# Projecting q, k and v in natural token order and making the residue order afterwards

### What does this kernel compute?

```python
h = rms_norm(x, norm1_g)
proj = h @ w_in                      # 1024 -> q|k|v (768 each) | z (2*768) | gates (2*1024)
q, k, v, z, g_a, g_b = split(proj)
q = rope(rms_norm(q per head, q_norm_g), positions)
k = rope(rms_norm(k per head, k_norm_g), positions)
# 12 heads of 64 in 3 groups of 4, (window, dilation) = (128,1), (512,4), (2048,16):
# query t attends keys t, t-d, ..., t-window; positions of equal residue mod d
# form a subsequence (to_res), on which the pattern is a causal band
outs, lses = dilated_window_attention per group
attn = outs weighted by softmax of lses over the groups
sgu = spatial_gating(gelu(z), ...)
x = x + (sigmoid(g_a) * (attn @ w_branch_a) + sigmoid(g_b) * (sgu @ w_branch_b)) @ w_out
x = x + MoE(rms_norm(x))             # top 4 of 32 experts
```

### What does the change do?

All projections take h in natural token order, into four PSUM banks in turn. One rotary table is kept, half as long. For q and k of groups 1 and 2 the residue order is made where ScalarE copies the transposed tile out of PSUM, by a read with a stride. For the values of groups 1 and 2 SyncE stores 512 columns of vtok to DRAM and loads them back with partition m holding tokens 4m to 4m+3. The first weighted product of group 1 (u == 4) waits for that load. The scratch for the expert table no longer lies in the rotary table.

```diff
@@ setup @@
-        cos_t = sb("cos_t", [P, 8, HALF])
-        sin_t = sb("sin_t", [P, 8, HALF])
+        cos_t = sb("cos_t", [P, TT, HALF])
+        sin_t = sb("sin_t", [P, TT, HALF])
...
-        meta_i = cos_t[0:1, 0:4 * MI // HALF, :].rearrange("p a c -> p (a c)").bitcast(I32)
+        meta_i = sb("meta_i", [1, 4 * MI], I32)[:, :]
+        v_rows = nc.dram_tensor("v_rows", [T, AW - GW], F32, kind="Internal").ap()
+        PROJ_BANKS = 4
@@ sync @@
+                if n == 10:
+                    sp.wait_ge(proj_read, PROJ_BANKS + 36)
+                    sp.dma_start(v_rows.rearrange("(t p) c -> p t c", p=P), vtok[:, :, GW:AW]).then_inc(v_stored, 16)
+                if n == 11:
+                    sp.wait_ge(v_stored, 16)
+                    sp.dma_start(vtok[:, :, GW:AW], v_rows.rearrange("(m s) c -> m s c", s=4)).then_inc(v_turned, 16)
@@ scalar @@
-            ae.sem_inc(proj_read, 2)
+            ae.sem_inc(proj_read, PROJ_BANKS)
-                        ae.copy(dst, bank[:, n % 2, 0:CW]).then_inc(proj_read, 1)
+                        ae.copy(dst, bank[:, n % PROJ_BANKS, 0:CW]).then_inc(proj_read, 1)
...
-                    ae.copy(qkT[:, (r // 2) * KA + 2 * g + r % 2, :], bank[:, 6, :]).then_inc(pair_e, 1)
+                    dst, src = qkT[:, (r // 2) * KA + 2 * g + r % 2, :], bank[:, 6, :]
+                    if g > 0:
+                        dst = dst.rearrange("p (s m) -> p s m", s=4)
+                        src = src.rearrange("p (m s) -> p s m", s=4)
+                    ae.copy(dst, src).then_inc(pair_e, 1)
@@ vector @@
-                    for order, hs in ((0, slice(0, HPG)), (1, slice(HPG, HEADS))):
-                        n = hs.stop - hs.start
-                        cs = cos_t[:, order * TT + t, :].unsqueeze(1).to_broadcast([P, n, HALF])
-                        sn = sin_t[:, order * TT + t, :].unsqueeze(1).to_broadcast([P, n, HALF])
-                        ve.tensor_tensor(prod[:, 0, hs, :], b[:, hs, :], sn, ALU.mult)
-                        step(ve.tensor_tensor(prod[:, 1, hs, :], a[:, hs, :], sn, ALU.mult))
-                        ve.tensor_tensor(a[:, hs, :], a[:, hs, :], cs, ALU.mult)
-                        step(ve.tensor_tensor(b[:, hs, :], b[:, hs, :], cs, ALU.mult))
+                    cs = cos_t[:, t, :].unsqueeze(1).to_broadcast([P, HEADS, HALF])
+                    sn = sin_t[:, t, :].unsqueeze(1).to_broadcast([P, HEADS, HALF])
+                    ve.tensor_tensor(prod[:, 0], b, sn, ALU.mult)
+                    step(ve.tensor_tensor(prod[:, 1], a, sn, ALU.mult))
+                    ve.tensor_tensor(a, a, cs, ALU.mult)
+                    step(ve.tensor_tensor(b, b, cs, ALU.mult))
@@ tensor @@
-            def project(out_bank, group, t, n):
+            def project(out_bank, t, n):
                 wh, wl = high(n), low(n)
+                tokens = slice(t * P, (t + 1) * P)
                 for k in range(KD):
-                    ins = three_passes(bank[:, out_bank, 0:CW], order_cols(h_high[:, k, :], group, t),
-                                       order_cols(h_low[:, k, :], group, t), wh[:, k, :], wl[:, k, :],
-                                       k == 0, k == KD - 1)
+                    ins = three_passes(bank[:, out_bank, 0:CW], h_high[:, k, tokens], h_low[:, k, tokens],
+                                       wh[:, k, :], wl[:, k, :], k == 0, k == KD - 1)
                 return ins
-                        project(n % 2, g, t, g).then_inc(proj_done, 1)
+                        project(n % PROJ_BANKS, t, g).then_inc(proj_done, 1)
...
+                if u == 4:
+                    pe.wait_ge(v_turned, 16)
-                    pe.wait_ge(proj_read, 36 + s + 1)
-                    ins = project(s % 2, 0, t, 9 + c)
+                    pe.wait_ge(proj_read, PROJ_BANKS + 36 + s - 1)
+                    ins = project(s % 2, t, 9 + c)
```

More of the change, by code:

```diff
@@ L132, in hybrid_layer @@
         xr = flat[:, 0:TT * D].rearrange("p (t n) -> p t n", t=TT)
-        trig = flat[:, TT * D:TT * D + 4 * 8 * HALF].rearrange("p (a u c) -> p a u c", a=4, c=HALF)
+        trig = flat[:, TT * D:TT * D + 4 * TT * HALF].rearrange("p (a u c) -> p a u c", a=4, c=HALF)
         at_h2 = KD * T + CH + KA * T
@@ L195, in hybrid_layer @@
         g1 = sb("g1", [P, KD])
-        pos_i = sb("pos_i", [P, 8], I32)
-        pos_f = sb("pos_f", [P, 8])
+        pos_i = sb("pos_i", [P, TT], I32)
+        pos_f = sb("pos_f", [P, TT])
         inv_f = sb("inv_f", [P, HALF])
@@ L266, in hybrid_layer @@
         proj_done, proj_read = sem("proj_done"), sem("proj_read")
+        v_stored, v_turned = sem("v_stored"), sem("v_by_residue")
         sq_done, sq_read, hvar, hroot = sem("squares_done"), sem("squares_read"), sem("head_var"), sem("head_root")
@@ L308, in hybrid_layer @@
         smalls = [
-            (pos_i[:, 0:4], pos.rearrange("(j p) -> p j", p=P)),
-            (pos_i[:, 4:8], pos.rearrange("(p j) -> p j", p=P)),
+            (pos_i[:, :], pos.rearrange("(j p) -> p j", p=P)),
             (qkg[:, 0, :], q_norm_g[0].partition_broadcast(P)),
@@ L648, in _ @@
                 if kind < 2:
-                    ae.wait_ge(proj_read, 2 + 12 * (kind + 1))
+                    ae.wait_ge(proj_read, PROJ_BANKS + 12 * (kind + 1))
                     for t in range(TT):
@@ L694, in _ @@
                     half, ready = (ztok, ztok_ready) if s == 12 else (utok, utok_ready)
-                    ae.wait_ge(proj_read, 2 + 36 + s)
+                    ae.wait_ge(proj_read, PROJ_BANKS + 36 + s)
                     for t in range(TT):
@@ L860, in _ @@
             ang, n_t = trig[:, 0], trig[:, 1]
-            step(ve.tensor_tensor(ang, pos_f[:, :].unsqueeze(2).to_broadcast([P, 8, HALF]),
-                                  inv_f[:, :].unsqueeze(1).to_broadcast([P, 8, HALF]), ALU.mult))
+            step(ve.tensor_tensor(ang, pos_f[:, :].unsqueeze(2).to_broadcast([P, TT, HALF]),
+                                  inv_f[:, :].unsqueeze(1).to_broadcast([P, TT, HALF]), ALU.mult))
             for which, dst in ((0, trig[:, 2]), (1, trig[:, 3])):
@@ L1352, in _ @@
                         pe.wait_ge(ln_done, TT)
-                        pe.wait_ge(proj_read, 62)
+                        pe.wait_ge(proj_read, PROJ_BANKS + 60)
                     for g in (2 * s - 50, 2 * s - 49):
```

### What does the profiler show before the change?

The page is one execution under the profiler, slowest core; times in us unless marked ns, Lnnn a source line. Parts: engine busy times, 40 slices in busy tenths (PEclk is TensorE's granted clock), DMA queues, the critical chain, the costliest instruction groups (busy, mean ns, idle before and its releaser), DMA issues.

```text
span 1695.2 us, 25779 instructions
## 1 busy us (share of the span) xinstructions
PE 1576.9 (93%) x9003; PEld 866.4 (51%) x9004; DVE 484.7 (29%) x1297; ACT 407.4 (24%) x619; POOL 302.7 (18%) x194
## 2 busy tenths in 40 slices
PE   5999999899999799998999999999999999989996
PEld 5999988668889433332433333333333333323332
DVE  6065245640022322222222222322222212223221
ACT  4212244632221212212121112221211212221111
POOL 4234125446540201000000000000000010000000
PEclk9999999989999599999999999999999999999998
DMA  6111121223252689999999999999999999999994
GB/s 198 50 50 49 30 70 51 63 69 105 87 211 111 250 314 384 397 400 401 407 399 401 392 353 345 390 401 387 381 401 396 363 382 388 393 391 406 399 397 161
DMA packets 121816, 475.58 MB, mean 281 GB/s; under 512 B 11340, under 2 KB 46680, under 8 KB 88952
## 3 DMA queue, kind: packets, MB, share of 16 engines
q1 hardware_dynamic: 112920, 451.53, 68.2%
q0 software_dynamic: 7824, 23.60, 6.1%
q10 hardware_dynamic: 1040, 0.00, 0.0%
HBM read 457.28 MB, written 19.92 MB: 282 GB/s over the span
## 4 chain that ended last, share of the span: by engine, by line
PE 70%; DMA 16%; DVE 7%; issue 3%; ACT 2%; POOLq 1%; SPq 0%; POOL 0%; DVEq 0%; ACTq 0%
PE bank L1541 20%; PE bank L1567 17%; PE bank L1246 8%; PE bank L1248 8%; PE bank L1247 8%; DMA ring<-in_w_gate_up 7%; DMA y_acc<-work,idx 6%; DMA work<-hf_rows,idx_next 2%; PE bank L1500 1%; PE bank L1506 1%; PE bank L1553 1%; PE bank L1554 1%; PE bank L1551 1%; ACT work L824 1%; DVE work L1195 1%
## 5 line engine op out<-in xcount | busy, mean ns | idle before, releaser
L1541 PE MATMUL bank<-ring,work 128*32 128x512 f32 (+2 forms) x3968 | 593.5, 604 | 14.8 <-DMA ring<-in_w_gate_up 12.5
L1541 PEld LDWEIGHTS bank<-ring,work 128*32 128x32 f32 (+2 forms) x3968 | 171.9, 120 | 379.6 <-issue 348.6
L1567 PE MATMUL bank<-ring,work 128*64 128x512 f32 (+2 forms) x1024 | 352.2, 605 | 9.0 <-DVE work L1209 9.0
L1567 PEld LDWEIGHTS bank<-ring,work 128*64 128x64 f32 (+2 forms) x1024 | 115.2, 152 | 195.9 <-issue 193.7
L811 ACT COPY work<-bank 128x512 f32<-128x512 f32 x64 | 37.5, 585 | 479.1 <-PE bank L1541 479.1
L1170 DVE COPY sc<-sc 128x2 f32<-128x2 f32 x32 | 5.4, 169 | 459.9 <-POOLq L610 459.9
L1246 PE MATMUL bank<-buf_s,h_high 128*128 128x256 f32 x384 | 123.2, 321 | 2.9 <-DVE h_low L848 2.3
L1247 PE MATMUL bank<-buf_s,h_high 128*128 128x256 f32 x384 | 120.6, 314 | 0.0
L1248 PE MATMUL bank<-buf_s,h_low 128*128 128x256 f32 x384 | 120.5, 314 | 0.0
L580 POOL DMA_INDIRECT work<-hf_rows,idx_next x33 | 30.9, 936 | 412.1 <-issue 237.2
L607 POOL DMA_INDIRECT y_acc<-work,idx x16 | 25.2, 1578 | 435.2 <-issue 435.2
(11 more groups left out here) (284 smaller groups left out, 1990.4 us busy)
## 6 DMA issues: line engine op xcount, KB each, us to landing
ring<-in_w_gate_up SPq DMA_DIRECT2D x256, 1024.0 KB, 14.9
ring<-in_w_down SPq DMA_DIRECT2D x128, 1024.0 KB, 14.5
ring<-in_w_in SPq DMA_DIRECT2D x23, 1024.0 KB, 5.3
work<-in_x SPq DMA_DIRECT2D x8, 512.0 KB, 6.4
ring<-in_w_out SPq DMA_DIRECT2D x4, 1024.0 KB, 5.0
ring<-in_w_branch_b SPq DMA_DIRECT2D x4, 768.0 KB, 4.2
ring<-in_w_branch_a SPq DMA_DIRECT2D x4, 768.0 KB, 4.2
hf_rows<-work SPq DMA_DIRECT2D x5, 512.0 KB, 9.5
```

The source lines that it names most:

```text
L1541: ins = pe.matmul(bank[rows, b, :], xgT[:, k, slots], ring[:, k, cols * BW:(cols + 1) * BW], start=(k == 0), stop=(k == KD - 1))
L1567: ins = pe.matmul(out_ap, a_j, ring[:, s, at:at + BW], start=(j == 0), stop=(j == KF - 1))
```

### What were the times without the change?

| | |
|---|---|
| median of 3 runs | 1696.24 us |
| span of the profiled execution | 1695.2 us |
| PE busy | 1576.9 us (93%), 9003 matmuls |
| PEld busy | 866.4 us (51%) |
| DVE / ACT / POOL busy | 484.7 / 407.4 / 302.7 us |
| share of the three projection lines (1246 to 1248) in the chain that ended last | 8% each |
| granted TensorE clock, 0 to 280 us | 1.00 |

### What happened to the run time?

The kernel now needs 3.8% less time.

The changed kernel takes 1634.86 us (median of 4 runs, 1629.81 to 1640.86) against 1697.76 us of the kernel before, run beside it: ratio 0.9624, 95% interval 0.9582 to 0.9667. The profiled execution has a span of 1632.7 us, 62.5 us less than 1695.2.

What follows compares the result with a forecast made beforehand. The prediction took TensorE to bound the kernel, through its 36 projection steps. 1696.2 us less 65.3 us for natural order plus 2 us of stall gave 1633 us, range 1625 to 1644, faster 0.97.

Steps and rivals of the forecast that it cites:

- The main step: 24 strided projection steps, groups 1 and 2: natural order cuts each from 5.60 to 2.88 us, 65.3 us off the path.
- the rival, the supply of weights: Projection steps: weight supply sets the 5.60 us, steps stay long, added waits of 5 to 10 us, 1704 us; slower 0.02.
- The stall: Projections: ScalarE's squares for k wait for VectorE's rope of q; four banks cover 11.5 us, 1 to 3 us stall allowed.
- The sum: Whole kernel: 1696.2 us less 65.3 us for the projection steps plus 2 us of stall gives 1633 us.
- The stages behind keep their length: Stages after the projections: they keep their length and move ahead whole.
- What was held to be hidden: Value round trip (2 x 1 MB, about 5 us each), some 40 us before its first reader; eight strided PSUM copies hidden.

### Why was the prediction right?

**The main step.** The prediction said that the weight load of h at every fourth column made 24 of the 36 projection steps 5.60 us long in place of 2.88, and that natural order takes 24 x 2.72 = 65.3 us off the path. That is what happened and it is the main cause of the result: with natural order as the only edit to the old kernel the time was 1642.84 us against 1698.82, 56.0 us less (ratio 0.9672), where the whole change brought 62.9 us (0.9624). The steps of all groups come every 2.88 us in the changed kernel. That run also rules out the rival, the supply of weights: its chunks came as before.

**What in the stride costs.** With every second token in place of every fourth the steps stayed at 2.88 us and the kernel took 1638.3 us (one run). With half the moving columns under the old stride of four the loads still came every 0.23 us, at full clock (34.80 to 36.50 us) as at half, and the step stayed at 5.60 us. So the load of the stationary tile takes 0.23 us at a distance of 16 bytes and 0.12 us or less at 8 or 4, and the matmuls come no faster than their loads. The Trainium skill, page SBUF — State Buffer, section "Door 1: The DMA port swizzle (why `[64,N]` ≈ `[32,N]`)", has the rule of 16-byte lines with at least two hits; the traces at 4, 8 and 16 bytes agree, and decide against the 4 fp32 elements that the passage gives as a free stride.

**The stall.** The prediction allowed 1 to 3 us because ScalarE's squares of k would wait until VectorE had rotated q. The wait was 2.55 us, and by this very way: ScalarE was away from its copies from 95.47 to 108.69 us, and TensorE, four banks ahead, stopped from 106.5 to 109.1 us. Norm and rope of q took 42.6 us (61.86 to 104.45), where the forecast had some 40. With two banks the wait was 8.3 us and the kernel took 1642.5 us; with six there was no wait.

**The term that was left out.** No step of the sum had the clock. After the wait TensorE was granted 1.2 GHz for some 3 to 4 us: the next step took 4.67 us from its first matmul to its copy (109.09 to 113.76) where the first step of the old kernel took 3.17 (23.44 to 26.61), 1.5 us more. With six banks neither the wait nor this drop was there, and the set-up came 3.7 us earlier, though the whole kernel was not faster (1638.8 us). Another drop stood at the first step, 24.15 to 28.82 us, for 1.5 us, and the first step also began 0.7 us later. Neither is the work of the change: the old kernel with natural order alone had the same drop (granted clock 0.66 between 24 and 29 us, first step at 24.03 us), and the changed kernel with two banks had not (1.00, first step at 23.76 us).

**The sum.** The forecast had 65.3 - 2 = 63.3 us of lead at the set-up. Measured: 65.3 - 2.6 (wait) - 1.5 (clock behind it) - 2.2 (first step) = 59.0. The remaining 0.5 us, 59.5 in all, is an excess of the old stretch over its 36 steps: the prediction took it to start at about 23.7 us, but its first matmul came at 23.44, so it was 170.0 us long and not 169, while the changed stretch is 0.5 us longer than its steps, its wait and its two low clocks. "The stages behind keep their length" was right for set-up and attention (129.2 and 129.35 us) and for the experts (1103.5 us in both). Between them 3.0 us came back, in stretches where the granted clock was 0.98 to 1.00 in place of 0.96.

**What was luck.** The 1633 us are closer to 1634.9 than their terms: the projections gave 3.8 us less than forecast, and the stretch from the attention slots to the experts 3.0 us more. The second of these stood in no term of the forecast and is not the work of the change: the profile of the changed kernel has 266.0 us there, and the old kernel, natural order alone, the stride of two, six banks and two banks have 269.0, 268.7, 269.0, 268.9 and 273.4 us for the same code. The runs of the changed kernel spread over 11 us (1629.8 to 1640.9), so a hit within 2 us says little. What the runs bear out is the mechanism and the 60 or so us.

**What was held to be hidden and was.** The value store was issued at 134.31 us and landed in 4.8 us, the reload at 150.51 us in 7.4 us, where the forecast had about 5 us each; the first product that reads these values came at 213.82 us, and TensorE's waits name no DMA there. The strided copies from PSUM take 0.59 us like the plain ones. k's rope ended at 142.2 us, ahead of the first transposes that read k (146.76 us, in the third slot).

**The rest of the change.** Four banks and one rotary table are worth 8.9 us of projection time (set-up at 133.88 us against 142.74 with natural order alone), of which four banks against two are 5.7 us of wait. In the medians that is 1642.8 against 1634.9 us, with intervals that overlap (0.9645 to 0.9699 and 0.9582 to 0.9667), so in the whole time it is not shown.

### What carries over to other kernels?

Read how often a result leaves PSUM, by form of operand, and not TensorE's busy share: it stood at 100% in both kinds of steps, while one was twice as long. Where a reorder is needed, keep the columns of a float32 stationary operand at most 8 bytes apart, and put a wider stride into a copy or a DMA that isn't on the path. Once the steps are short, count how long the engine that empties the banks is away, and give TensorE banks for that time: a stop costs itself and, some of the time, a stretch at half clock behind it. Here that was worth some 4 us up to the set-up, too little to be seen in the whole time.

### What did the runs show of the hardware that was not expected?

- A natural 128-column load is close to the limit too: with 128 moving columns in place of 256 a natural step fell only from 2.88 to 2.68 us, 0.112 us a matmul at full clock. The Trainium skill, page TensorE: Matmul & The Clock Gate, section "LDWEIGHTS (loading the stationary operand)", gives a load as columns / 1.2 ns, by which 128 columns are an estimated 107 ns; at full clock the trace is close to it, and at half clock the natural step of the same run took 5.13 us, 0.214 us a matmul.
- The load at stride four doesn't depend on the granted clock: with 128 moving columns it came every 0.23 us at 1.00 (34.80 to 36.50 us) and at 0.50, and the steps took 5.60 us at 0.50 as with 256 columns at 1.00. The natural steps with 128 moving columns do: 2.68 us at 1.00, 5.13 us at 0.50.
- Halving the moving columns made the kernel slower (1723.2 us against 1701.95 beside it): from about 37 to 215 us the granted clock was 0.50 although the profile calls TensorE 100% busy (74 matmuls from 43 to 60 us). One run of each.
- The same idle time does not always bring the clock down: ahead of the first step 2.27 us left 2.4 GHz in the kernel before, 2.24 us in the changed one was followed by 1.2 GHz. The idle time doesn't order the runs either: 2.13 us (natural order alone) was followed by the drop, 2.36 us (two banks) was not.
